# A hybrid diffusion block on one core: the early stages in another order

## The chip, the core and the metric

The kernel runs on one core of a Trainium2 chip. The metric is the device time in microseconds (us) of one execution. The engines are TensorE (PE), VectorE (DVE), ScalarE (ACT), GpSimd (POOL, hardly used here) and SyncE (SP, which issues the weight transfers). Everything is float32; products of the wide kind are made from a high and a low part in a reduced format (fp32r), three matmuls for one.

## What is computed

One layer over 256 latent tokens and 256 context tokens of width 2048. Cut to what the early stages and their neighbours need:

```python
m  = split(silu(c) @ w_ada + b_ada, 6)             # modulation; the same with c_ctx
h  = rmsnorm(x, g_mix) * (1 + scale) + shift       # for latent and for context tokens
p  = h @ w_in                                      # context: only keys, values, LRU input
# Hyena filter, from 256 positions:
f  = sin(freq * (z @ w1 + b1)); f = sin(freq * (f @ w2 + b2)); taps = (f @ w3) * window
taps = taps * rsqrt(sum(taps * taps) + eps); spectrum = rfft(taps)
# three token mixers on the columns of p:
#   windowed grouped-query attention, Hyena long convolution, RG-LRU in both directions
x  = x + gate * merge(mixers) @ w_out
# then: modulated norm, grouped top-2 mixture of 16 experts, gated residual, final norm
```

## The kernel before

Channels lie on the 128 partitions, tokens in the free dimension. `norm_x` holds both streams, 16 tiles of channels by 2 x 256 tokens. Weights come as chunks of 128 x 2048 (1 MB) into `ring`, eight slots, issued by SP in the order in which PE uses them; `ring_out` counts chunks that PE is done with, and a load into a slot waits until the count says that the slot is free (`load`, L331). Each engine has its own program, written out by hand, and goes through it in order; they meet at semaphores.

**Modulation.** A panel of w_ada is four chunks, 16 matmuls of 512 columns into bank 6 of PSUM (`ada_panel`). ACT copies the row (`ada_copy`, L900), PE turns it (`ada_turn`, L437), DVE adds the bias (`ada_add`, L1159 and L1161). Panels 0 to 3 are the shift, 4 to 7 the scale of the first norm. A panel's copy waits for the turn of the one before. The first eight panels stand at the start; two more stand with the wide panels, six with the narrow ones.

**Between the first eight panels** stand: the squares of both streams (DVE, 16 times 512 columns, L1171) with 16 matmuls that sum them over partitions (`mean_squares`), root (L913), reciprocal (L1222), the normalising of `norm_x` (32 instructions, L1190); and the Hyena filter: two small matmuls with sines (`filter_input`, `reduced`), taps in four banks of PSUM (`filter_taps`, windowed on DVE at L1200, squared at L1202), their sums and differences (L1205, L1209), the spectrum (`filter_spectrum`, copied by ACT), twice, and the norm of the taps (`filter_norm`).

**Wide panels.** The 1024 columns of w_in that both streams need are two panels of four chunks. With the last modulation known, DVE scales and shifts `norm_x` (L1259), ACT rounds it to a high part (`both_hi`, L960), DVE takes the low part (`both_split`, L1254). A weight chunk is split in the same way: high part on ACT (`wide_split`, L950), low part on DVE (`early_low`, L1240). For each of 4 k-tiles of a chunk and 4 blocks of columns PE makes three matmuls of 512 columns:

```python
mm(PS[:, c, :], wl, high, start=kt == 0, stop=False)
mm(PS[:, c, :], wh, low, start=False, stop=False)
last = mm(PS[:, c, :], wh, high, start=False, stop=kt == KT - 1)
```

After each wide panel one modulation panel follows, and ACT and DVE copy two banks each to `kvx` (`evacuate`).

**Narrow panels.** Six panels for the latent tokens alone, each followed by a modulation panel; the mixers' work is woven in after each chunk (`weave_mixers`). The first nine slots of it hold the LRU gates: PE, then sigmoid, tanh, exponential and square root on ACT with table loads between, then products and scans on DVE (L1313 to L1330), back to PE. At the end of a panel DVE copies bank 0 (L1423, counted by `nar_dve`) and ACT bank 1 (L1037, `nar_act`); the next panel waits for both. Merge, output projection and experts follow in the same order of queues.

Of the kernel before, what the change touches and what calls it, by code (L numbers as in the profile page):

```python
# [22 lines left out]
P = 128  # L23
D = 2048
# [31 lines left out]
HIGH_AGE = (2, 2, 5, 3, 3, 3, 3, 3)  # L56
MAC_LOAD = (6, 8, 10, 12, 14, 16, 17, 19)
# [56 lines left out]
def build(nc, w_ada, w_in, w_br, w_out, w_exp, x_t, ctx_t, params, consts, lru_w, windows, filt_in, filt_w, out):  # L114
    with ExitStack() as ctx:
# [53 lines left out]
        taps = pr_flat[:, 0:2048].rearrange("p (n d c) -> p n d c", n=2, d=2)  # L169
        tapsum = pr_flat[:, 2048:4096].rearrange("p (n d c) -> p n d c", n=2, d=2)  # L170
# [39 lines left out]
        def early_hi(n):  # L210
# [54 lines left out]
            sq_ready norm_mm norm_root norm_ready h_ready  # L265
            arg_mm arg_ready sin_ready tap_mm tapsum_ready spec_mm spec_copied tnorm_mm tnorm_root
            kv_dve kv_act nar_dve nar_act
# [13 lines left out]
         sq_ready, norm_mm, norm_root, norm_ready, h_ready,  # L281
         arg_mm, arg_ready, sin_ready, tap_mm, tapsum_ready, spec_mm, spec_copied, tnorm_mm, tnorm_root,
         kv_dve, kv_act, nar_dve, nar_act,
# [43 lines left out]
        def _(sp):  # L327
# [85 lines left out]
        def _(pe):  # L413
# [8 lines left out]
            def ada_panel(a, turn, slot0):  # L422

                pe.wait_ge(ada_copied, START + a)
                for q in range(4):
                    chunk(turn, slot0 + q)
                    for k in range(4):
                        last = mm(PS[32 * k:32 * k + 32, 6, :], silu_c[:, 4 * q + k, :], ring[:, slot0 + q, k, :],
                                  start=q == 0, stop=q == 3, tile_position=(0, 32 * k))
                    last.then_inc(ring_out, 1)  # L430

# [60 lines left out]
            def filter_input(i):  # L492
                if i == 0:
                    pe.wait_ge(in_filt, 16)
                    mm(PS[0:FILTER_HIDDEN, 4, 0:T], fin[0:33, 256:320], fin[0:33, 0:256]).then_inc(arg_mm, 1)
                else:
                    pe.wait_ge(sin_ready, 1)
                    mm(PS[0:FILTER_HIDDEN, 3, 0:T], fin[0:64, 320:384], fh[0:64, :]).then_inc(arg_mm, 1)

            def mean_squares():  # L500
                for kt in range(KT):
                    pe.wait_ge(sq_ready, kt + 1)
                    mm(PS[:, 5, :], ones, sq[:, kt % 2], start=kt == 0, stop=kt == KT - 1).then_inc(norm_mm, 1)

            def filter_taps(o):
# [3 lines left out]
                for u in range(4):  # L509
                    nt, d = u // 2, u % 2  # L510
                    if o:
                        pe.wait_ge(spec_copied, u + 1)
                    mm(PS[:, u, :], fh[0:64, nt * P:(nt + 1) * P],
                       fw3[0:64, (2 * o + d) * 512:(2 * o + d + 1) * 512]).then_inc(tap_mm, 1)

            def filter_spectrum(o):
                pe.wait_ge(tapsum_ready, o + 1)
                for u in range(4):
                    cs, kk = u // 2, u % 2
                    for nt in range(2):  # L520
                        last = mm(PS[:, u, :], dft[:, nt, cs * T + kk * P:cs * T + (kk + 1) * P],
# [3 lines left out]
            def filter_norm():  # L525
                for o in range(2):
                    for c in range(CT):
                        last = mm(PS[:, 4, 4 * o + c:4 * o + c + 1], tsum[:, o, c * P:(c + 1) * P], ones[:, 0:1])
                last.then_inc(tnorm_mm, 1)

            pe.wait_ge(silu_ready, 1)
            for a in range(ADA_FIRST):
                ada_panel(a, a // 2, 4 * (a % 2))
                if a == 0:
                    pe.wait_ge(in_con, 16)
                ada_turn(a)
                if a == 0:
                    mean_squares()
                if a in (1, 2):
                    filter_input(a - 1)  # L540
                if a in (3, 5):
# [1349 lines left out]
```

## Time and profile before

| | |
|---|---|
| Median of 3 runs | 1513.09 us (1512.97 to 1514.02) |
| Profiled execution, its own time | 1513.24 us |
| Its span, first to last instruction | 1511.5 us |
| PE busy | 1387.9 us, 92% |
| DVE busy | 756.6 us, 50% |
| ACT busy | 397.8 us, 26% |
| HBM read | 430.93 MB, 286 GB/s over the span |

A share over the whole span says little where stages differ. So the rows further down are read by stretch: for each stretch the busy time of every engine, the TensorE clock that was granted (1.00 is 2.4 GHz, 0.50 is 1.2 GHz) and the share of time in which the 16 DMA engines moved data. Times in them are us from the start of the span.

### The profile page before, as it was taken

To read this page: it belongs to the slowest core of one execution; us is meant where nothing else is said; L and a number is where in the kernel's file an instruction comes from. 1 tells how busy PE (TensorE), PEld (TensorE's weight loads), DVE (VectorE), ACT (ScalarE), POOL (GpSimd) and SP (SyncE) were. 2 spreads that over 40 slices of the span, in tenths; PEclk is the share of its full clock that TensorE was granted. 3 is DMA by queue.
4 is the path that set the end of the run, shared out by engine and by line. 5 is a ranking of instruction groups with operands and counts; after the bars stand their busy time and mean duration, and the time that the engine had idled before them with its cause. 6 is when DMAs were issued, how large, how long until landed. Compare 5 with 4: busy or idle time off the path is not lost.

```text
span 1511.5 us, 21896 instructions
## 1 busy us (share of the span) xinstructions
PE 1387.9 (92%) x8892; PEld 1003.9 (66%) x8892; DVE 756.6 (50%) x1253; ACT 397.8 (26%) x413; POOL 0.2 (0%) x4
## 2 busy tenths in 40 slices
PE   4788999889999999999999979969999998999986
PEld 1226777768887888999999979944444443434433
DVE  1746328685666645676676756572222222313315
ACT  0114227635443233233333333230000000000001
POOL 0000000000000000000000000000000000000000
PEclk9889999999999999999999989969999999999998
DMA  9995436455555349777776775507999999999992
GB/s 373 421 364 230 192 110 252 171 220 227 223 223 200 114 162 394 273 263 276 271 273 253 272 283 193 172 23 309 421 420 422 420 421 420 421 421 420 422 421 122
DMA packets 59565, 434.16 MB, mean 287 GB/s; under 512 B 6624, under 2 KB 6688, under 8 KB 7456
## 3 DMA queue, kind: packets, MB, share of 16 engines
q1 hardware_dynamic: 58176, 421.55, 70.0%
q10 hardware_dynamic: 1312, 11.50, 1.8%
q8 instruction: 58, 0.95, 0.3%
q14 instruction: 19, 0.16, 0.0%
HBM read 430.93 MB, written 2.10 MB: 286 GB/s over the span
## 4 chain that ended last, share of the span: by engine, by line
PE 78%; DVE 9%; DMA 8%; ACT 3%; issue 2%; SPq 0%; ACTq 0%; DVEq 0%
PE ps L417 76%; DMA ring<-w_exp 5%; DMA norm_x<-ctx_t 2%; DMA lru_m<-w_exp 2%; DVE norm_x L1190 1%; DVE ring_r L1240 1%; DVE kvx L1715 1%; ACT arena L986 0%; PE ps L615 0%; DVE kvx L1739 0%; PE ps L437 0%; DVE arena L1328 0%; DVE arena L1316 0%; DVE arena L1313 0%; DVE arena L1322 0%
## 5 line engine op out<-in xcount | busy, mean ns | idle before, releaser
L417 PE MATMUL ps<-norm_x_r,ring_r 128*128 128x256 f32 x1408 | 407.1, 289 | 22.9 <-DVE proj L1423 14.4
L417 PEld LDWEIGHTS ps<-norm_x_r,ring_r 128*128 128x128 f32 x1408 | 272.4, 193 | 27.5 <-DVE proj L1423 16.1
L417 PE MATMUL ps<-norm_x_r,arena_r 128*128 128x256 f32 (+1 forms) x1120 | 236.5, 290 | 0.0
L417 PEld LDWEIGHTS ps<-norm_x_r,arena_r 128*128 128x128 f32 x1120 | 184.3, 192 | 2.5
L1470 DVE TENSOR_TENSOR ring_r<-ring,arena_r 128x2048 fp32r<-128x2048 f32 x52 | 118.9, 2289 | 120.7 <-ACT arena_r L1056 96.6
L417 PE MATMUL ps<-norm_x_r,spare_r 128*128 128x256 f32 x736 | 139.9, 283 | 0.0
L417 PE MATMUL ps<-ring,arena 128*64 128x512 f32 x512 | 116.0, 597 | 6.5 <-ACT arena L1130 5.3
L1056 ACT ACTIVATE arena_r<-ring 128x2048 fp32r<-128x2048 f32 x42 | 80.2, 1912 | 152.8 <-PE ps L417 145.6
L417 PEld LDWEIGHTS ps<-norm_x_r,spare_r 128*128 128x128 f32 x736 | 116.8, 191 | 0.6 <-issue 0.5
L417 PE MATMUL ps<-arena_r,proj_r 128*128 128x256 f32 (+1 forms) x576 | 108.5, 297 | 4.8 <-DVE kvx L1715 4.8
L417 PEld LDWEIGHTS ps<-arena_r,proj_r 128*128 128x128 f32 x576 | 86.0, 192 | 27.2 <-issue 19.5
L417 PE MATMUL ps<-ring,silu_c 128*32 128x512 f32 x576 | 71.8, 636 | 18.9 <-DMA ring<-w_ada 10.2
L417 PE MATMUL ps<-proj_r,ring_r 128*128 128x256 f32 (+1 forms) x256 | 80.7, 315 | 6.2 <-DVE ring_r L1240 4.5
L417 PEld LDWEIGHTS ps<-ring,arena 128*64 128x64 f32 x512 | 37.8, 136 | 67.7 <-issue 64.8
L417 PE MATMUL ps<-norm_x_r,proj_r 128*128 128x256 f32 (+1 forms) x352 | 80.9, 313 | 0.0
L1706 DVE TENSOR_TENSOR proj_r<-ps,proj_r 128x512 fp32r<-128x512 f32 x32 | 22.1, 691 | 103.8 <-ACT proj_r L1134 103.8
L417 PE MATMUL ps<-proj_r,arena_r 128*128 128x256 f32 (+1 forms) x320 | 64.7, 294 | 0.0
L417 PE MATMUL ps<-arena_r 128*128 128x256 f32 (+1 forms) x240 | 62.6, 315 | 0.7 <-DVE arena_r L1668 0.7
L417 PEld LDWEIGHTS ps<-norm_x_r,proj_r 128*128 128x128 f32 x352 | 60.3, 202 | 3.1 <-issue 0.5
L1673 DVE COPY spec<-ps 128x512 f32<-128x512 f32 x24 | 16.6, 691 | 90.7 <-PE ps L417 90.7
L417 PE MATMUL ps<-ring,norm_x 128*64 128x512 f32 x256 | 57.8, 596 | 3.5 <-DMA ring<-w_exp 3.5
L417 PEld LDWEIGHTS ps<-arena_r 128*128 128x128 f32 x240 | 41.8, 193 | 28.7 <-issue 27.3
(287 smaller groups left out, 2127.8 us busy)
## 6 DMA issues: line engine op xcount, KB each, us to landing
ring<-w_exp SPq DMA_DIRECT2D x128, 1024.0 KB, 21.0
ring<-w_in SPq DMA_DIRECT2D x80, 1024.0 KB, 4.9
ring<-w_ada SPq DMA_DIRECT2D x72, 1024.0 KB, 9.5
norm_x<-w_exp SPq DMA_DIRECT2D x32, 1024.0 KB, 18.7
ring<-w_br SPq DMA_DIRECT2D x16, 1024.0 KB, 4.8
ring<-w_out SPq DMA_DIRECT2D x16, 1024.0 KB, 4.8
con<-w_exp SPq DMA_DIRECT2D x16, 1024.0 KB, 19.6
lru_m<-w_exp SPq DMA_DIRECT2D x16, 1024.0 KB, 21.5
```

The lines of the kernel that those rows point to most:

```text
L417: return pe.matmul(o, l, r, start=start, stop=stop, **kw)
L1056: f(w_hi[HIGH_OF[slot]], ring[:, slot], ACT.Copy).then_inc(split_hi, 1)
L1190: last = dve.tensor_tensor(norm_x[:, s, kt, :], norm_x[:, s, kt, :], rbc[:, s * T:(s + 1) * T], ALU.mult)
L1240: dve.tensor_tensor(ring_r[:, slot, k:k + 2], ring[:, slot, k:k + 2], high[:, k:k + 2], ALU.subtract).then_inc(early_split_lo, 1)
L1470: dve.tensor_tensor(ring_r[:, slot], ring[:, slot], w_hi[HIGH_OF[slot]], ALU.subtract).then_inc(split_lo, 1)
L1673: dve.tensor_copy(xg[to][:, 2 * v:2 * v + 2, :], PS[:, 6 + v % 2, :].rearrange("p (f t) -> p f t", f=2)).then_inc(acc_done, 1)
L1706: dve.tensor_tensor(yg_lo[n % 2], PS[:, 4 + n % 2, :], yg_hi[n % 2], ALU.subtract).then_inc(dn_split, 1)
L1715: last = dve.scalar_tensor_tensor(out=x, in0=PS[:, 6 + v_ % 2, f * T:(f + 1) * T], scalar=mod[:, 5 * KT + 2 * v_ + f, 0:1], in1=x, op0=ALU ...
```

## The change

The modulation panels are taken in the order 0, 4, 1, 5, 2, 6, 3, 7: each two of them give shift and scale of a quarter of the channels. After each two stands one chunk of the first wide panel, the last one directly behind the third. SP's list of loads is written out (`EARLY_LOADS`), with each wide chunk's load put ahead of one to two loads that are used before it; it also waits for the context's landing ahead of the fifth chunk. ACT issues the filter's inputs ahead of the streams'.

The filter now begins first and has its PSUM in banks 4 and 5, with a wait for each to come free; the four banks 0 to 3 belong to the wide panel from its first chunk on. Squares are taken by ACT, two tiles at a time, and added up by DVE, so that two matmuls sum them. Squares of taps go to ACT as well. Normalising and scaling are one instruction (`scalar_tensor_tensor` with the scale and the reciprocal root); the shift is added in the making of the high part (ACT) and of the low part (DVE), so `norm_x` never holds the shifted value. In the narrow panels ACT copies both banks. Some scratch tensors move to other places.

```diff
+ADA_ORDER = (0, 4, 1, 5, 2, 6, 3, 7)
+ADA_AT = (0, 4, 8, 12, 17, 21, 26, 30)
+WIDE_AT = (16, 25, 34, 35, 40, 41, 42, 43)
+EARLY_LOADS = [*range(14), 16, 14, 15, *range(17, 23), 25, 23, 24, *range(26, 32), 34, 32, 33, 35]
...
-        taps = pr_flat[:, 0:2048].rearrange("p (n d c) -> p n d c", n=2, d=2)
-        tapsum = pr_flat[:, 2048:4096].rearrange("p (n d c) -> p n d c", n=2, d=2)
+        taps = spare[:, :].rearrange("p (n d c) -> p n d c", n=2, d=2)
+        tapsum = lru_m[:, :, :].rearrange("p u m -> p (u m)").rearrange("p (n d c) -> p n d c", n=2, d=2)
...
-        sq = arena[:, 0:1024].rearrange("p (b t) -> p b t", b=2)
-        rbc = arena[:, 1024:1536]
-        tsq = arena[:, 1536:3584].rearrange("p (n d c) -> p n d c", n=2, d=2)
-        tsum = arena[:, 3584:4608].rearrange("p (o c) -> p o c", o=2)
+        sq = [arena[:, 1024 * b:1024 * b + 1024].rearrange("p (s k t) -> p s k t", s=2, k=2) for b in range(5)]
+        rbc = mac[:, 0]
+        late = CONST_AT["idft"][0]
+        tsq = con[:, late:late + 2048].rearrange("p (n d c) -> p n d c", n=2, d=2)
+        tsum = [con[:, late + 2048:late + 2560], mac[:, 1]]
...
-            for s in range(RING):
-                load(0, s, w_ada[s], first=True)
-            with sp.Fori(1, T_WIDE) as i:
-                for s in range(RING):
-                    load(i, s, w_ada[i * RING + s])
-            with sp.Fori(0, 8) as i:
+            source = {at + q: w_ada[4 * a + q] for at, a in zip(ADA_AT, ADA_ORDER) for q in range(4)}
+            source.update({at: w_in[q] for q, at in enumerate(WIDE_AT[:4])})
+            for at in EARLY_LOADS:
+                if at == 4:
+                    sp.wait_ge(in_ctx, 16)
+                load(at // RING, at % RING, source[at], first=at < RING)
+            for s in range(4):
+                load(T_WIDE, 4 + s, w_ada[4 * ADA_FIRST + s])
+            with sp.Fori(1, 8) as i:
...
             def mean_squares():
-                for kt in range(KT):
-                    pe.wait_ge(sq_ready, kt + 1)
-                    mm(PS[:, 5, :], ones, sq[:, kt % 2], start=kt == 0, stop=kt == KT - 1).then_inc(norm_mm, 1)
+                pe.wait_ge(sq_added, 7)
+                for k in range(2):
+                    last = mm(PS[:, 0, :], ones, sq[4][:, :, k, :], start=k == 0, stop=k == 1)
+                last.then_inc(norm_mm, 1)
...
-                    if o:
-                        pe.wait_ge(spec_copied, u + 1)
-                    mm(PS[:, u, :], fh[0:64, nt * P:(nt + 1) * P],
+                    if u >= 2:
+                        pe.wait_ge(tap_used, 4 * o + u - 1)
+                    elif o:
+                        pe.wait_ge(spec_copied, u + 3)
+                    mm(PS[:, 4 + u % 2, :], fh[0:64, nt * P:(nt + 1) * P],
...
             def filter_norm():
+                pe.wait_ge(tsum_ready, 2)
+                pe.wait_ge(spec_copied, 8)
...
+            def wide_chunk(n, turned=None):
+                i, q = n // 4, n % 4
+                slot = WIDE_AT[n] % RING
+                for k in range(4):
+                    kt = 4 * q + k
+                    if k % 2 == 0:
+                        pe.wait_ge(early_split_lo, 2 * n + k // 2 + 1)
+                    if i == 0:
+                        pe.wait_ge(both_low, 2 * (kt + 1))
+                    high, low = both_hi[kt // 8][:, kt % 8], norm_r[:, :, kt, :]
+                    for c in range(4):
+                        wh, wl = wide_hi[n % 2][:, k, c * P:(c + 1) * P], ring_r[:, slot, k, c * P:(c + 1) * P]
+                        mm(PS[:, c, :], wl, high, start=kt == 0, stop=False)
+                        mm(PS[:, c, :], wh, low, start=False, stop=False)
+                        last = mm(PS[:, c, :], wh, high, start=False, stop=kt == KT - 1)
+                    if k == 0 and turned is not None:
+                        ada_turn(turned)
+                last.then_inc(ring_out, 1)
+            filter_input(0)
             pe.wait_ge(silu_ready, 1)
+            ada_panel(0, 0, ADA_AT[0], weave=lambda q: filter_input(1) if q == 1 else None)
+            filter_taps(0)
+            pe.wait_ge(in_con, 16)
+            ada_turn(0)
+            filter_spectrum(0)
+            filter_taps(1)
+            mean_squares()
+            ada_panel(1, 0, ADA_AT[1])
+            filter_spectrum(1)
+            ada_turn(1)
+            ada_panel(2, 0, ADA_AT[2])
+            ada_turn(2)
+            ada_panel(3, 0, ADA_AT[3])
+            wide_chunk(0, turned=3)
+            filter_norm()
+            ada_panel(4, 0, ADA_AT[4])
+            ada_turn(4)
+            ada_panel(5, 0, ADA_AT[5])
+            wide_chunk(1, turned=5)
+            ada_panel(6, 0, ADA_AT[6])
+            ada_turn(6)
+            ada_panel(7, 0, ADA_AT[7])
+            wide_chunk(2, turned=7)
+            wide_chunk(3)
+            ada_panel(ADA_FIRST, T_WIDE, 4)
             pe.wait_ge(tnorm_root, 1)
+            pe.wait_ge(kv_dve, 2)
+            pe.wait_ge(kv_act, 2)
+            wide_chunk(4)
+            wide_chunk(5, turned=ADA_FIRST)
+            wide_chunk(6)
+            wide_chunk(7)
+            ada_panel(ADA_FIRST + 1, T_WIDE + 1, 4)
...
+            act.dma_start(fin[0:64, :], filt_in).then_inc(in_filt, 16)
+            act.dma_start(fw3[0:64, :], filt_w).then_inc(in_fw3, 16)
             act.dma_start(con[:, 0:late], consts[:, 0:late]).then_inc(in_con, 16)
+            act.dma_start(win.rearrange("p d n c -> p (d n c)"), windows).then_inc(in_win, 16)
             act.dma_start(hl.rearrange("p k t -> p (k t)"), x_t).then_inc(in_x, 16)
             act.dma_start(hc.rearrange("p k t -> p (k t)"), ctx_t).then_inc(in_ctx, 16)
-            act.dma_start(fin[0:64, :], filt_in).then_inc(in_filt, 16)
-            act.dma_start(fw3[0:64, :], filt_w).then_inc(in_fw3, 16)
-            act.dma_start(win.rearrange("p d n c -> p (d n c)"), windows).then_inc(in_win, 16)
...
+            def pair_squares(j):
+                if j >= 4:
+                    act.wait_ge(sq_added, max(j - 4, 1))
+                f(sq[j % 4], norm_x[:, :, 2 * j:2 * j + 2, :], ACT.Square).then_inc(sq_ready, 1)
+            def tap_squares(o):
+                act.wait_ge(taps_ready, o + 1)
+                if o:
+                    act.wait_ge(tsum_ready, 1)
+                f(tsq, taps, ACT.Square).then_inc(tsq_ready, 1)
+            def spectrum_copy(o, u):
+                act.wait_ge(spec_mm, 4 * o + u + 1)
+                f(spec[:, u, o, :], PS[:, 4 + u % 2, :], ACT.Copy).then_inc(spec_copied, 1)
+            def shifted_high(kt):
+                act.wait_ge(h_scaled, 2 * (kt + 1))
+                for s, b in ((0, 1), (1, 0)):
+                    f(both_hi[kt // 8][:, kt % 8, s], norm_x[:, s, kt, :], ACT.Identity,
+                      bias=mod[:, kt, b:b + 1]).then_inc(both_high, 1)
+            def wide_split(n):
+                turn, slot = WIDE_AT[n] // RING, WIDE_AT[n] % RING
+                act.wait_ge(ring_in[slot], (turn + 1) * 16)
+                if n >= 2:
+                    act.wait_ge(ring_out, WIDE_AT[n - 2] + 1)
+                else:
+                    act.wait_ge(tap_mm, 8)
+                f(wide_hi[n % 2], ring[:, slot], ACT.Copy).then_inc(early_split_hi, 1)
+            filter_sin(0)
+            filter_sin(1)
+            early_copy(0)
+            act.wait_ge(in_x, 16)
+            act.wait_ge(in_ctx, 16)
+            for j in range(4):
+                pair_squares(j)
+            tap_squares(0)
+            for u in range(4):
+                pair_squares(4 + u)
+                spectrum_copy(0, u)
+            act.wait_ge(in_con, 16)
+            act.wait_ge(norm_mm, 1)
+            f(rbc, PS[:, 0, :], ACT.Sqrt, bias=con_("eps"), scale=1.0 / D).then_inc(norm_root, 1)
+            early_copy(1)
+            tap_squares(1)
+            for u in range(4):
+                spectrum_copy(1, u)
+            for kt in range(4):
+                shifted_high(kt)
+            early_copy(2)
+            wide_split(0)
+            early_copy(3)
+            for kt in range(4, 8):
+                shifted_high(kt)
+            act.wait_ge(tnorm_mm, 1)
+            f(small[:, 0:8], PS[:, 4, 0:8], ACT.Sqrt, bias=con_("eps")).then_inc(tnorm_root, 1)
+            act.wait_ge(lam_exp, 1)
+            f(small[:, 24:32], small[:, 16:24], ACT.Exp, scale=-1.0).then_inc(lam_exp, 1)
+            early_copy(4)
+            wide_split(1)
+            early_copy(5)
+            for kt in range(8, 12):
+                shifted_high(kt)
+            early_copy(6)
+            wide_split(2)
+            early_copy(7)
+            for kt in range(12, 16):
+                if kt == 14:
+                    wide_split(3)
+                shifted_high(kt)
...
-                f(proj[:, 4 * i + 2:4 * i + 4, :], PS[:, 1, :].rearrange("p (s t) -> p s t", s=2), ACT.Copy).then_inc(nar_act, 1)
+                for h, taken in ((0, nar_first), (1, nar_second)):
+                    f(proj[:, 4 * i + 2 * h:4 * i + 2 * h + 2, :], PS[:, h, :].rearrange("p (s t) -> p s t", s=2), ACT.Copy).then_inc(taken, 1)
...
+            def add_squares():
+                for j in range(1, 8):
+                    dve.wait_ge(sq_ready, j + 1)
+                    if j > 1:
+                        dve.wait_ge(sq_added, j - 1)
+                    dve.tensor_tensor(sq[4], sq[0] if j == 1 else sq[4], sq[j % 4], ALU.add).then_inc(sq_added, 1)
...
+                    dve.tensor_tensor(taps[:, nt, d, :], PS[:, 4 + u % 2, :], win[:, d, nt, :], ALU.mult).then_inc(tap_used, 1)
+                dve.wait_ge(tap_used, 4 * o + 4)
                 if o:
                     dve.wait_ge(spec_mm, 4)
+                dve.tensor_tensor(tapsum[:, :, 0, :], taps[:, :, 0, :], taps[:, :, 1, :], ALU.add).then_inc(taps_ready, 1)
                 dve.tensor_tensor(tapsum[:, :, 1, :], taps[:, :, 0, :], taps[:, :, 1, :], ALU.subtract).then_inc(tapsum_ready, 1)
+            def tap_energy(o):
+                dve.wait_ge(tsq_ready, o + 1)
+                step.done(dve.tensor_tensor(tsum[o], tsq[:, 0, 0, :], tsq[:, 0, 1, :], ALU.add))
+                step.done(dve.tensor_tensor(tsum[o], tsum[o], tsq[:, 1, 0, :], ALU.add))
+                dve.tensor_tensor(tsum[o], tsum[o], tsq[:, 1, 1, :], ALU.add).then_inc(tsum_ready, 1)
...
+            def shifted_low(kt):
+                dve.wait_ge(both_high, 2 * (kt + 1))
                 for s, b in ((0, 1), (1, 0)):
+                    dve.scalar_tensor_tensor(out=norm_r[:, s, kt, :], in0=norm_x[:, s, kt, :], scalar=mod[:, kt, b:b + 1],
+                                             in1=both_hi[kt // 8][:, kt % 8, s], op0=ALU.add, op1=ALU.subtract).then_inc(both_low, 1)
+            def streams(q):
+                dve.wait_ge(ada_added, START + 2 * q + 2)
+                a = modA[:, 4 * q:4 * q + 4, :]
+                step.done(dve.tensor_scalar(a, mod[:, KT + 4 * q:KT + 4 * q + 4, :], 1.0, None, ALU.add))
+                g = par_("g_mix").rearrange("p (k b) -> p k b", b=2)
+                step.done(dve.tensor_tensor(a, a, g[:, 4 * q:4 * q + 4, :], ALU.mult))
+                for kt in range(4 * q, 4 * q + 4):
+                    for s, b in ((0, 1), (1, 0)):
+                        dve.scalar_tensor_tensor(out=norm_x[:, s, kt, :], in0=norm_x[:, s, kt, :], scalar=modA[:, kt, b:b + 1],
+                                                 in1=rbc[:, s * T:(s + 1) * T], op0=ALU.mult, op1=ALU.mult).then_inc(h_scaled, 1)
+                    if kt > 4 * q:
+                        shifted_low(kt - 1)
+                    if kt == 14:
+                        early_low(3)
+                shifted_low(4 * q + 3)
+            reduced(0, 1, "fb1")
+            reduced(1, 2, "fb2")
+            filter_windowed(0)
+            early_add(0)
+            add_squares()
+            tap_energy(0)
+            filter_windowed(1)
+            dve.wait_ge(norm_root, 1)
+            step.done(dve.reciprocal(rbc, rbc))
+            early_add(1)
+            streams(0)
+            early_add(2)
+            early_low(0)
+            early_add(3)
+            streams(1)
+            tap_energy(1)
+            early_add(4)
+            early_low(1)
+            early_add(5)
+            streams(2)
+            early_add(6)
+            early_low(2)
+            early_add(7)
+            streams(3)
+            dve.wait_ge(tnorm_root, 1)
+            step.done(dve.reciprocal(small[:, 8:16], small[:, 0:8]))
...
-                dve.wait_ge(ring_out, used(T_NAR + i, 4))
-                dve.tensor_copy(proj[:, 4 * i:4 * i + 2, :], PS[:, 0, :].rearrange("p (s t) -> p s t", s=2)).then_inc(nar_dve, 1)
```

## Rows read from the trace of the kernel before

**Rows 1.** all cores: span and mean granted clock

```profile
core 0: 1511.5 us, clock 0.970
```

**Rows 2.** the chain that ended last: start, length, what

```profile
2.78 24.88 DMA norm_x<-ctx_t
```

**Rows 3.** busy time by stage: stretch, PE, PEld, DVE, ACT, POOL, clock, DMA, GB/s

```profile
64.00:129.30 65.30, 48.40 (x213) 18.80 (x213) 29.46 (x55) 15.73 (x22) 0.00 (x0) 0.82 0.86 345
...
129.30:175.00 45.70, 45.69 (x196) 37.45 (x198) 32.67 (x78) 14.61 (x18) 0.00 (x0) 0.95 0.39 152
...
175.00:222.90 47.90, 47.90 (x233) 37.38 (x236) 11.02 (x13) 9.14 (x8) 0.00 (x0) 1.00 0.45 175
...
312.50:470.00 157.50, 156.78 (x1142) 133.10 (x1143) 103.05 (x214) 63.26 (x92) 0.00 (x0) 0.98 0.57 220
```

**Rows 4.** timeline of PE: start, length, instruction, idle time before it

```profile
22.17 1.94 PE L417 MATMUL ps<-ring,silu_c 128*32 128x512 f32 x8 [5.45 <-DMA ring<-w_ada]
...
46.57 3.64 PE L417 MATMUL ps<-ring,silu_c 128*32 128x512 f32 x32
...
71.10 7.19 PE L417 MATMUL ps<-kvx,proj 64*128 64x512 f32 x8
...
85.98 7.13 PE L417 MATMUL ps<-proj,con 128*128 128x512 f32 x16 [0.74 <-DVE proj L1209]
...
118.03 1.84 PE L417 MATMUL ps<-con,arena 128*128 128x1 f32 x16
...
129.87 0.63 PE L417 MATMUL ps<-norm_x_r,proj_r 128*128 128x512 f32 x1
...
130.30 0.63 PE L417 MATMUL ps<-proj_r 128*128 128x512 f32 x1
...
133.84 0.40 PE L417 MATMUL ps<-proj_r 128*128 128x512 f32 x1
...
134.07 0.39 PE L417 MATMUL ps<-proj_r,ring_r 128*128 128x512 f32 x1
...
270.53 0.58 PE L417 MATMUL ps<-norm_x_r,ring_r 128*128 128x256 f32 x1 [8.90 <-DVE proj L1423]
...
312.48 0.58 PE L417 MATMUL ps<-norm_x_r,ring_r 128*128 128x256 f32 x1 [5.49 <-DVE proj L1423]
```

**Rows 5.** timeline of DVE

```profile
48.73 3.35 DVE L1222 RECIPROCAL arena<-arena 128x512 f32<-128x512 f32 x1 [3.28 <-ACT arena L913]
...
53.64 1.32 DVE L1184 SCALAR_TENSOR_TENSOR proj<-proj 64x256 f32<-64x256 f32 x3
...
81.27 1.22 DVE L1205 TENSOR_TENSOR proj<-proj 128x1024 f32<-128x1024 f32 x1
...
127.83 2.35 DVE L1240 TENSOR_TENSOR ring_r<-ring,proj_r 128x1024 fp32r<-128x1024 f32 x2
...
311.73 0.69 DVE L1423 COPY proj<-ps 128x512 f32<-128x512 f32 x1
```

**Rows 6.** timeline of ACT

```profile
46.72 1.28 ACT L913 ACT_TABLE_LOAD   x1 [21.95 <-PE ps L417]
...
48.02 0.69 ACT L913 ACTIVATE arena<-ps,con 128x512 f32<-128x512 f32 x1
...
124.40 1.91 ACT L950 ACTIVATE proj_r<-ring 128x2048 fp32r<-128x2048 f32 x1 [0.29 <-issue]
...
223.85 2.00 ACT L942 ACTIVATE norm_x_r<-proj_r 128x1024 fp32r<-128x1024 f32 x2
...
307.58 0.58 ACT L1037 ACTIVATE proj<-ps 128x512 f32<-128x512 f32 x1
```

**Rows 7.** DMA issues, 0 to 200 us: size of one, us to landing

```profile
ring<-w_in SPq DMA_DIRECT2D x9, 1024.0 KB, 4.9
```

**Rows 8.** busy time and granted clock, two short stretches of 2 us

```profile
66.00:68.00 2.00, 0.00 (x0) 0.00 (x0) 1.83 (x8) 0.00 (x0) 0.00 (x0) 0.50 0.99 414
...
78.00:80.00 2.00, 2.00 (x13) 0.47 (x16) 1.64 (x2) 0.00 (x0) 0.00 (x0) 0.50 1.01 422
```

More of the change, by code:

```diff
@@ L532, in _ @@
[L532 to L541, printed above, removed]
-                    filter_taps((a - 3) // 2)
-                if a in (4, 6):
-                    filter_spectrum((a - 4) // 2)
-                if a == 6:
-                    filter_norm()
@@ L549, in _ @@
-            pe.wait_ge(spec_copied, 8)
-            pe.wait_ge(tnorm_root, 1)
-            for i in range(2):
-                if i:
-                    pe.wait_ge(kv_dve, 2)
-                    pe.wait_ge(kv_act, 2)
-                for q in range(4):
-                    if i and q == 1:
-                        ada_turn(ADA_FIRST)
-                    for k in range(4):
-                        kt = 4 * q + k
-                        if k % 2 == 0:
-                            pe.wait_ge(early_split_lo, 2 * (4 * i + q) + k // 2 + 1)
-                        if i == 0:
-                            pe.wait_ge(both_low, kt + 1)
-                        high, low = both_hi[kt // 8][:, kt % 8], norm_r[:, :, kt, :]
-                        for c in range(4):
-                            wh, wl = wide_hi[q % 2][:, k, c * P:(c + 1) * P], ring_r[:, q, k, c * P:(c + 1) * P]
-                            mm(PS[:, c, :], wl, high, start=kt == 0, stop=False)
-                            mm(PS[:, c, :], wh, low, start=False, stop=False)
-                            last = mm(PS[:, c, :], wh, high, start=False, stop=kt == KT - 1)
-                    last.then_inc(ring_out, 1)
-                ada_panel(ADA_FIRST + i, T_WIDE + i, 4)
@@ L955, in evacuate @@
                     f(kvx[:, 4 * i + c, :, :], PS[:, c, :].rearrange("p (s t) -> p s t", s=2), ACT.Copy).then_inc(kv_act, 1)
-            wide_split(0)
-            for kt in range(KT):
-                act.wait_ge(h_ready, kt + 1)
-                f(both_hi[kt // 8][:, kt % 8], norm_x[:, :, kt, :], ACT.Copy).then_inc(both_high, 1)
-                if kt in (1, 11, 15):
-                    wide_split({1: 1, 11: 2, 15: 3}[kt])
             wide_split(4)
@@ L1185, in reduced @@
                 dve.tensor_scalar(a, a, 3.1415925, -3.1415925, ALU.min, ALU.max).then_inc(arg_ready, 1)
-            def normalise_streams():
-                for kt in range(KT):
-                    for s in range(2):
-                        last = dve.tensor_tensor(norm_x[:, s, kt, :], norm_x[:, s, kt, :], rbc[:, s * T:(s + 1) * T], ALU.mult)
-                last.then_inc(norm_ready, 1)
             def filter_windowed(o):
@@ L1215, in _, with early_add @@
             dve.tensor_scalar(small[:, 56:64], par_("sink"), -1.0, None, ALU.mult).then_inc(lam_exp, 1)
[L1217 to L1232 removed]
+            def early_add(j):
+                ada_add(ADA_ORDER[j], j)
             def early_low(n):
[L1236 removed]
+                slot = WIDE_AT[n] % RING if n < 8 else n % 4 if n < 32 else (n - 32) % RING
                 high = wide_hi[n % 2] if n < 8 else early_hi(n - 8)
@@ L1241, in early_low @@
                                       ALU.subtract).then_inc(early_split_lo, 1)
-            dve.wait_ge(ada_added, START + ADA_FIRST)
-            dve.wait_ge(norm_ready, 1)
-            def scale_gain(first, gain, cols):
-                step.done(dve.tensor_scalar(modA[:, :, 0:cols], mod[:, first:first + KT, 0:cols], 1.0, None, ALU.add))
-                g = par_(gain).rearrange("p (k b) -> p k b", b=2 if cols == 2 else 1)
-                step.done(dve.tensor_tensor(modA[:, :, 0:cols], modA[:, :, 0:cols], g, ALU.mult))
```

131 lines of the change are left out of this document (34 added, 97 removed).

## The prediction

> **What bounds the kernel now.** I read the whole first: one core, mean granted clock 0.97 [rows 1]; the profiled execution took 1513.24 us with a span of 1511.5. The sums go against 1513.2; the median of the runs is 1513.09, 0.15 lower, so nothing is converted. About 0.2% (3 us) is what can be told from no change.
>
> The chain of waits starts with the transfer of the context, which lands at 2.8 + 24.9 = 27.7 us [rows 2]. The stages [rows 3] say the rest. From 64 to 129.3 PE is busy 48.4 of 65.3 us, DMA 0.86: a stage of weight arrival and waits. From 129.3 to 222.9 PE has no idle time, with DMA at 0.39 and 0.45: this is the two wide panels and two modulation panels, bound by PE. From 312.5 on PE is again full until 470. Between 222.9 and 312.5 PE waits twice for DVE's copy of a narrow panel (8.90 and 5.49 us [rows 4]). So work with idle transfers stands behind transfers with idle PE. The change moves half of that PE work forward.
>
> **Prices** (us). Matmuls [rows 4]: a modulation panel 3.64; one chunk of it 0.9 at the full clock, 1.94 at half; four taps 3.6 to 7.19; a spectrum 7.13; the filter norm 1.84; a turn some 0.7 (four transposes of 128 columns, where 512 columns are 7.13 / 8 = 0.89); a wide matmul starts every 0.23 at 2.4 GHz and every 0.43 at 1.2 GHz, so a wide chunk (48) is 10.9 or 20.6. DVE [rows 5]: 0.69 for 512 columns, 1.22 for 1024, 0.44 for a fused operation on 256, reciprocal 3.35, one chunk's low part 2.35. ACT [rows 6]: 1.91 for a chunk's high part, 1.0 for 1024 columns, table load 1.28. A 1 MB chunk lands 4.9 after an issue into an idle queue [rows 7]; otherwise each takes 1.05 MB / 422 GB/s = 2.5 us, the rate of the full stretch [rows 8].
>
> **Part 1, squares and filter first.** Sixteen mean-square matmuls become two: some 16 us of PE saved, but ahead of the chain's end PE had idle time, so I credit none of it apart. The new order: context lands after four chunks (4.2 MB) and 7.1 MB of inputs (the sizes stand in the arrays' shapes), 11.3 MB / 0.42 = 26.9 us after the first issues, about 29.4. The queue of SP now waits for it before chunk 4: that chunk lands at 34.4 and chunk 11 at 51.8. On PE: panel 0 ends at 24.1 (its last chunk comes at 22.2 as before [rows 4], half clock), taps 30.9, windowing and the two tap sums (0.69 + 1.22 + 1.22) 34.1, spectrum 43.5 (part of it at half clock). ACT squares eight blocks of 1.0 from 29.4, with tap squares (1.9) and spectrum copies (0.6) between; DVE adds seven times 1.22 and ends at 44.6. Tap energy (3 x 0.7) 46.8; the second taps in two banks need DVE to free a bank, 49.3; mean squares 51.1; panel 1 54.7; second spectrum 61.8; turn 62.5. Beside it root (1.28 + 0.69) and reciprocal (3.35) end at 56.5, hidden. The modulation of quarter 0 is known at 63, where before the wide panels, and what they need, began with the stage at 129.3.
>
> **Part 2, the woven stage.** A quarter is 16 fused operations of 0.44 plus small ones, 7.5 us on DVE; ACT's high parts keep pace. What is queued behind: the copy of panel 2 stands behind ACT's four shifted high parts (69.5), so panel 2, done at 66.1, is turned at 71.3 and panel 3 ends at 76.5. Wide chunk 0 (10.9, plus 0.7 for the turn and 2.0 for a start at half clock) ends at 90.1. Its turn lets DVE begin quarter 1 at 82.8, ended 90.3; tap energy 92.8 holds the filter norm, 94.6. Panel 4's first chunk (95.5) frees the load of wide chunk 1's weights, (ring_out 18), which stands in SP's queue ahead of two others that could have gone; transfers are idle from some 88. It lands at 100.4, the two behind it at 105.4. Panel 5 106.3; wide chunk 1, with 1.0 for the clock, 118.9. The same again: issue 119.8, landings 124.7 to 129.7; panel 7 130.6; wide chunk 2 with its turn 142.2; chunk 3 153.1 (its split and the last quarter, ended near 144, hide behind chunk 2); panel 8 3.6, which covers the bank evacuation (two copies of 0.69), 156.7; the second wide panel as before (its stage of 47.9 less a panel of 3.64 [rows 3, 4]) 44.2: **200.9 instead of 222.9, 22 us gained**. Bounds: if no load ever waited, chunk 35 would land at 34.4 + 31 x 2.5 = 112; panel 7, two wide chunks, panel 8 and the second panel follow: 180, gain 43. If each of the eight hand-overs between PE, ACT and DVE cost another 2 us, gain 6.
>
> The Trainium skill, ScalarE: Activation LUTs, section What ACT_TABLE_LOAD costs, puts a switch of function tables at about 2.66 us, a drain on top of the load. In this trace the load takes 1.28 and the square root behind it starts 1.30 after the load's start [rows 6]. By the page three switches on my chain (norm root, tap root, exponential) would add 4 us to a time near 1486; I keep the trace's price.
>
> **Part 3, narrow panels.** DVE's copy goes to ACT. At the end of narrow panel 1 DVE copies at 311.73, behind the scan, and PE starts at 312.48 at half clock; ACT had copied its half at 307.58 in 0.58 [rows 4, 5, 6]. With both on ACT (0.1 + 0.58 more) PE could start at 308.7 instead; panel 0 shows the same distance (start 270.53), 3.8 us. The mixers' chain between the two is started by PE's first chunk of panel 1, so it moves too: 7.6 in all. At the second place PE's idle time shrinks from 5.5 to under 2 us, so the clock stays up: 2.3 more. DVE then holds a rotation (low part 2.35, rotation 1.5), about 0.4 lost. **Gain 9.5.** Lower bound 0, if the low part of the next chunk, still behind the scan on DVE, is what PE waits for; upper 10. For the four panels after 312.5 the added 0.58 on ACT stands beside a modulation panel of 3.64 on PE: nothing, or 4 x 0.6 = 2.4 if ACT is late there.
>
> The rest (PE-bound to 470, then merge and experts) stands behind in order, its loads are limited by the same rings, and moves whole. **Sum: 1513.2 - 22 - 9.5 = 1481.7, forecast 1482.**
>
> **Rivals.** *A, arrival alone is the bound.* The hand-overs are shorter than I add them and the loads never starve: 1513.2 - 43 - 9.5 = 1461. For it: DMA is at 0.86 in the stage before, and PE's sum is small. Against: the in-order wait for ring_out 18 and 27 in SP's queue.
>
> *B, the narrow gain is not there.* PE waits for the low parts on DVE instead of the copy: 1513.2 - 22 - 0 = 1491.
>
> *C, the lower clock takes the woven stage, and it is slower.* In the stage before, the clock fell in an idle stretch of PE after 64 and was still 0.50 at 78 to 80, with PE busy since 71 on taps and a modulation panel [rows 4, 8]. If wide chunks 0 to 3 all run at 1.2 GHz, they cost 4 x 9.7 = 39 more; panels 2 to 8 at half clock 7 x 3.5 = 24; less the 3 counted and some 10 hidden behind loads: 50 us more, 1532. It is slower than before from 31.5 on, which is three chunks at half clock and one panel. Against: at 129.9 the wide matmuls started at 1.2 GHz and by 133.8 ran at 2.4 [rows 4]; nothing but wide matmuls ran between. The Trainium skill, TensorE: Matmul & The Clock Gate, section HAM oscillation, has a loop whose short bursts between waits for DMA each start at the low clock; modulation panels are such bursts, wide chunks are not.
>
> *D, hand-overs cost more than I gave* (semaphores, ACT's queue in its order), gain of part 2 near 10: 1494.
>
> **How the numbers follow.** Forecast 0.45 (own range 1473 to 1489), A 0.15, B 0.17, D 0.16, C 0.05, no net change 0.02 (D at its worst, with B: 1507 to 1516). Leaving out C and the ends of A and D, the range is 1463 to 1499. Faster 0.93, within 0.2% 0.02, slower 0.05.
>
> **What would show it.** In the profile of after: wide matmuls between about 76 and 90 us; the last evacuation of the wide panels (now 222.9) near 201; pitch 0.23 in most of the woven chunks, else C; DMA idle in stretches near 56, 88 and 113, else A; PE's waits naming ACT's proj copy, not DVE, in the narrow panels, with the start of narrow panel 2 some 30 us earlier than 312.5; if that wait names the low part, B. The forecast is wrong if the evacuation comes before 190 or after 212, or if something behind 312.5 gives the gain back.

## The result and the profile after

Measured: 1503.38 us in the median (1500.4 to 1504.93, four runs) against 1513.55 before; the ratio is 0.9927, 95% interval 0.9915 to 0.9938. The forecast was 1482, with 1463 to 1499 as its range. Faster was right; of the 31.5 us forecast 10.2 came, and the time lies outside the range.

The stages of the changed kernel, in the cuts of [rows 3] (stretch, PE, PEld, DVE, ACT, POOL, clock, DMA, GB/s):

```profile
28.50:64.00 35.50, 27.95 (x72) 9.84 (x72) 18.88 (x18) 17.09 (x19) 0.00 (x0) 0.81 0.81 326
64.00:129.30 65.30, 54.34 (x318) 28.78 (x316) 29.69 (x73) 20.98 (x37) 0.00 (x0) 0.92 0.81 331
129.30:175.00 45.70, 43.37 (x211) 31.20 (x212) 22.48 (x57) 14.19 (x17) 0.00 (x0) 0.96 0.92 371
```

PE now does 54 instead of 48 us of work between 64 and 129.3, and DMA is at 0.92 instead of 0.39 in the stretch behind: wide matmuls and transfers do lie side by side. The clock is 0.92, where it was 0.82.

Up to the end of the narrow panels 25.3 of the 31.5 us forecast were won. DVE's copy behind the second wide panel, then the turn of a modulation panel at the end of the narrow ones (first line before, second after), and the first token turns behind the output projection (third before, fourth after):

```profile
475.63 0.18 DVE L1159 TENSOR_REDUCE small<-ps 128x8 f32<-128x32 f32 x1
...
1008.71 1.10 PE L746 MATMUL ps<-con,norm_x 128*128 128x128 f32 x4
```

```profile
205.35 1.29 DVE L1370 COPY kvx<-ps 128x512 f32<-128x512 f32 x2 [15.12 <-PE ps L425]
...
450.33 0.18 DVE L1235 TENSOR_REDUCE small<-ps 128x8 f32<-128x32 f32 x1
...
1000.12 1.11 PE L777 MATMUL ps<-con,norm_x 128*128 128x128 f32 x4
```

The first fence is the timeline of the kernel before, the second that of the changed one. At the copy (222.9 before [rows 3]) the changed kernel leads by 17.5 us; at the end of the narrow panels by 25.3; at the token turns by 8.6. So 16.7 us are lost between 450 and 1000, in a stretch whose code the change does not touch: the prediction had named this as a sign that it would be wrong. PE's waits there, 560 to 1000 us, changed kernel (engine, line, what it waited for: us in total, times, longest):

```profile
PE ps L425 <- issue: 9.7, 4, 3.0
PE ps L425 <- DVE spec_r L1579: 7.8, 1, 7.8
...
```

The 7.8 us behind DVE are in the kernel before too. The four waits named issue are new. They stand at the two places where the merge's loop goes back to its start (timeline of PE, changed kernel):

```profile
664.87 0.95 PE L425 MATMUL ps<-con,arow 128*128 128x1 f32 x8
667.91 0.58 PE L425 MATMUL ps<-norm_x_r,ring_r 128*128 128x256 f32 x1 [2.09 <-issue]
...
673.38 0.79 PE L425 MATMUL ps<-norm_x_r,arena_r 128*128 128x256 f32 x2 [2.97 <-issue]
...
767.01 0.95 PE L425 MATMUL ps<-con,arow 128*128 128x1 f32 x8
...
769.65 0.58 PE L425 MATMUL ps<-norm_x_r,ring_r 128*128 128x256 f32 x1 [1.69 <-issue]
...
775.12 0.80 PE L425 MATMUL ps<-norm_x_r,arena_r 128*128 128x256 f32 x2 [2.97 <-issue]
...
869.06 0.95 PE L425 MATMUL ps<-con,arow 128*128 128x1 f32 x8
```

The same places in the kernel before go through without a gap:

```profile
688.70 0.95 PE L417 MATMUL ps<-con,arow 128*128 128x1 f32 x8
689.51 0.36 PE L417 MATMUL ps<-norm_x_r,ring_r 128*128 128x256 f32 x1
...
782.63 0.95 PE L417 MATMUL ps<-con,arow 128*128 128x1 f32 x8
...
876.56 0.95 PE L417 MATMUL ps<-con,arow 128*128 128x1 f32 x8
```

The eight small matmuls on `arow` end each pass. By them the lead is 23.8 us at the end of the first pass, 15.6 at the end of the second and 7.5 at the end of the third: the first return costs 8.2 us and the second 8.1, together 16.3 of the 16.7. Outside them 1.5 are lost ahead of the first return (25.3 to 23.8) and 1.1 won behind the loop (7.5 to 8.6).

The last matmuls of a pass end at 665.82; the next pass begins 2.1 us later, runs 2.5 us, and stands still again for 3.0. The wait list names no engine and no load that releases it. The granted clock falls as well; busy time and clock of the two stretches in the changed kernel:

```profile
665.00:675.00 10.00, 4.94 (x26) 4.57 (x25) 8.14 (x7) 3.71 (x2) 0.00 (x0) 0.60 0.58 213
767.00:777.00 10.00, 5.34 (x29) 4.96 (x28) 8.19 (x7) 3.71 (x2) 0.00 (x0) 0.62 0.58 213
```

and of the stretch around the same place before:

```profile
689.00:699.00 10.00, 10.00 (x85) 10.00 (x85) 8.13 (x7) 5.53 (x3) 0.00 (x0) 1.00 0.77 280
```

One more line differs, in the list of DMA queues, among those of kind instruction (packets, MB, share). Before, then after:

```profile
q8 instruction: 58, 0.95, 0.3%
```

```profile
q8 instruction: 75, 1.23, 0.3%
```

Seventeen packets more, eight or nine for each of the two returns. From 700 to 860 us the kernel before fetches no packet on this queue at all; the changed kernel fetches all the way. In the changed kernel a packet of this queue goes out within 1.2 us of the start of each of the four stops, at 664.7, 670.9, 766.9 and 772.9. The theory formed from that, F: PE's program reaches it in packets of 0.95 MB / 58 = 16 KB. PE keeps some of them. Before, the loop's body lay so that all of it was still there at each return; the change shortened PE's program ahead of the loop (14 matmuls of the mean squares went), the body now touches one packet more, and every return waits for its code. Which packets are kept no trace shows; that part stays a supposition. The rival R: the loop meets its loads, or ACT and DVE, in another phase, and the length of the program is nothing.

### The profile page after: what moved, and what is told of

Read it like the earlier page. It is cut to its first block, busy times and chain, and to the rows that moved or that the text cites. A ratio compares the mean times of both kernels' runs of the same rounds, so it can differ in the third digit from the quotient of the medians.

```text
span 1503.1 us, 21753 instructions
## 1 busy us (share of the span) xinstructions
PE 1379.9 (92%) x8864; PEld 1001.5 (67%) x8864; DVE 742.6 (49%) x1226; ACT 413.0 (27%) x443; POOL 0.2 (0%) x4
## 4 chain that ended last, share of the span: by engine, by line
PE 74%; DMA 11%; DVE 7%; ACT 4%; issue 3%; ACTq 0%; SPq 0%; DVEq 0%
PE ps L425 73%; DMA ring<-w_exp 7%; DMA norm_x<-ctx_t 2%; DMA lru_m<-w_exp 2%; DMA ring<-w_ada 1%; DVE ring_r L1297 1%; DVE kvx L1794 1%; ACT arena L1060 0%; PE ps L646 0%; PE ps L448 0%; DVE kvx L1818 0%; ACT arena L943 0%; DVE arena L1397 0%; DVE arena L1394 0%; DVE norm_x L1315 0%
## 5 line engine op out<-in xcount | busy, mean ns | idle before, releaser
L425 PE MATMUL ps<-norm_x_r,arena_r 128*128 128x256 f32 (+1 forms) x1120 | 241.4, 295 | 5.9 <-issue 5.9
L425 PEld LDWEIGHTS ps<-norm_x_r,arena_r 128*128 128x128 f32 x1120 | 188.9, 197 | 9.0 <-issue 6.5
```

The source lines that it names most:

```text
L425: return pe.matmul(o, l, r, start=start, stop=stop, **kw)
```

## Experiments

**1. Give PE's program its length back.** A float32 matmul is taken as four instructions: the profile counts two matmuls for each, and as many weight loads (21753 instructions in the changed kernel, 21809 in this run, 56 for 14). Fourteen tiny ones were put where PE waits for its first inputs; they compute nothing that is used.

```diff
-            filter_input(0)
             pe.wait_ge(silu_ready, 1)
+            for _ in range(14):
+                mm(PS[0:32, 7, 0:1], silu_c[:, 0, :], silu_c[:, 0, 0:1])
+            filter_input(0)
```

> The changed kernel plus 14 tiny matmuls (one column each) at the start of PE's program, where PE waits for inputs; they compute nothing that is used. They bring PE's program back to about the length it had before the merge loop. Theory F (fetch): the changed kernel loses some 15 us in the merge loop because PE's loop body lies differently in what is fetched as instructions, and is fetched anew in each pass (two pairs of waits named issue, 2.1 + 3.0 and 1.7 + 3.0 us, each followed by matmuls at 1.2 GHz). By it the issue waits in the merge loop go, instruction packets fall from 75 back to near 58, and the time is 1486 to 1492. Rival R (the loop's late start meets its loads or ACT and DVE in another phase): nothing about the length of PE's program matters, 1503.

Measured: 1486.63 (ratio to the kernel before 0.9811, interval 0.9795 to 0.9827). It is faster than the changed kernel by 16.8 us, with more to execute. This run has no wait named issue on PE up to 1000 us, and its queue of kind instruction is back at 58 packets, as before the change. Since the edit touches PE's program alone, that queue's count follows PE's program. The wide panels end at 206.88, 1.5 later than in the changed kernel, so the early stages did not win it. This is as F says. R is not yet out, as the 1.5 us are a shift of phase too.

**2. Put the kernel before into the bad position.** A packet is taken here to hold 256 instructions, which experiment 3 tries. If only the place within a packet counts, 56 fewer is then the same as 200 more: 50 tiny matmuls ahead of its first panel.

> The kernel before plus 50 tiny matmuls ahead of its first panel (4 instructions each with their weight loads: 200, which is 56 short of 256, the 16 KB of one instruction packet at 64 bytes each, an estimate). Nothing else changed. Theory F: if the position within a packet is what counts, this is the position of the changed kernel, and the kernel before gets the same issue waits in the merge loop: 1513 + 15 = 1526 to 1530. Rival R: 1513 to 1515, the pads being hidden behind the wait for the third and fourth chunk.

Measured: 1532.05 (ratio 1.0115, 1.0098 to 1.0132), 17 us slower than the 1514.8 of the kernel before, timed beside it; that is 2 above F's range. The copy of the wide panels moves by 1.5 us only (224.42). PE's waits in it from 560 on, and its instruction queue:

```profile
PE ps L417 <- issue: 10.7, 4, 3.5
...
q8 instruction: 76, 1.25, 0.3%
```

So the loss belongs to no computation of the change. The old kernel can be given it.

**3. A whole packet, half the pad, three quarters of a packet.** The same edit with 64, 7 and 45 tiny matmuls on the changed kernel: by the count, 256, 28 and 180 instructions.

> The changed kernel plus 64 tiny matmuls: 256 instructions by the estimate of 4 each, one whole packet of 16 KB. If the position within a packet decides, the loop lies as in the changed kernel and the issue waits are back: 1503 to 1507 (the pads themselves partly hidden). If a longer program, or any pad at the start, is what helped in e1, 1487 to 1490.

> The changed kernel plus 7 tiny matmuls (28 instructions by the estimate of 4 each). It places the edge: either the waits are gone as with 14 (1487) or still there as with none (1503). Theory F allows either and nothing between; a time half way would speak against a fixed edge.

> The changed kernel plus 45 tiny matmuls (180 instructions by the estimate). The loop's body has 768 matmuls of two instructions, some 1,600 with the rest, 6.3 packets of 256. If seven packets are what is kept, some 150 to 190 of 256 positions are free of waits: with good positions from 28 to 56 on, 180 is still good or just over the edge. Good: 1488 to 1490. Bad: 1505 to 1507.

Measured: with 64, 1505.54 (0.9944, 0.9927 to 0.996), 76 packets and four issue waits of 9.8 us together; with 7, 1485.6 and 58 packets; with 45, 1486.3 and 58 packets. The two good ones have two runs each (45 came out below the 1488 to 1490 expected of a good position), and the distance of 19 us to the bad one is far above their spread (1483.25 to 1489.34). With 0 and 256 bad and 28, 56 and 180 good, the pattern fits a period of one packet. A longer program as such is no help: 64 is bad where 45 is good. Where the two edges lie exactly was not tried. R falls with these: the wide panels end at 204.6 in the bad kernel with 64, between 201.3 (7) and 206.9 (14), which are good; so phase does not sort them. In all thirteen traces of this case the slow returns and 75 or 76 packets go together, and so do 58 packets and no such waits.

The Trainium skill, Runtime: NRT & Kernel Launch, section Instruction fetch mechanics, says that an engine's instructions come in blocks of 16 KiB, 256 instructions, by a DMA queue of its own, that TensorE's memory for them has 128 KiB, and that a taken branch whose target lies outside the current window of two blocks has to fetch it before it can go on. The runs agree on the block (0.95 MB / 58, and the period above), and, where a return is slow, on the branch (9.7 us of waits at two returns). On the window they differ: this loop, of 768 matmuls of two instructions and some more, is about 6.3 blocks by estimate, and the kernel before goes back over it with no packet from 700 to 860 us, so for PE more than two blocks are kept. How many exactly no run here shows. The loop stays whole in most of the positions tried and not in all.

**4. The narrow panels alone, from both sides.** In the changed kernel DVE copies bank 0 again (`e3`); in the kernel before ACT copies both banks (`e4`, shown, with lines shortened at the three dots):

```diff
-                f(proj[:, 4 * i + 2:4 * i + 4, :], PS[:, 1, :]...).then_inc(nar_act, 1)
+                for h, taken in ((0, nar_dve), (1, nar_act)):
+                    f(proj[:, 4 * i + 2 * h:4 * i + 2 * h + 2, :], PS[:, h, :]...).then_inc(taken, 1)
...
-                dve.wait_ge(ring_out, used(T_NAR + i, 4))
-                dve.tensor_copy(proj[:, 4 * i:4 * i + 2, :], PS[:, 0, :]...).then_inc(nar_dve, 1)
```

> The changed kernel, but in the narrow panels DVE copies bank 0 as before. By my step for the narrow panels (measured between the two traces: 7.5 to 8.4 us of lead won there) the time is 1503 + 8 = 1511. If the lead came from elsewhere (the earlier start of the stage), 1503.

> The kernel before, with only one part of the change: ACT copies both banks of a narrow panel. If that part alone carries the gain of the narrow panels and is kept to the end, 1513 - 8 = 1505, with no issue waits in the merge loop. If it is given back behind, 1513.

Measured: 1512.1 (0.9988, 0.9978 to 0.9997), 8.7 slower than the changed kernel; and 1505.55 (0.9942, 0.9926 to 0.9959), 9.2 faster than the kernel before. The part is worth the same at both ends, and all of it reaches the end of the kernel. PE's timeline in the changed kernel, at the starts of narrow panels 1 and 2:

```profile
249.29 0.55 PE L425 MATMUL ps<-norm_x_r,ring_r 128*128 128x256 f32 x1 [5.18 <-ACT proj L1112]
...
288.31 0.35 PE L425 MATMUL ps<-norm_x_r,ring_r 128*128 128x256 f32 x1 [1.76 <-ACT proj L1112]
```

The waits were 8.90 and 5.49 for DVE [rows 4] and are 5.18 and 1.76 for ACT; after the second the first matmul takes 0.35, not 0.58, as at the full clock.

**5. The order of the loads.** From here on every kernel has the 14 tiny matmuls of experiment 1 and is compared with its 1486.6.

```diff
-EARLY_LOADS = [*range(14), 16, 14, 15, *range(17, 23), 25, 23, 24, *range(26, 32), 34, 32, 33, 35]
+EARLY_LOADS = [*range(36)]
```

> e1 (the changed kernel with 14 tiny matmuls ahead, 1486.6), with SP's early loads in the order of use: the wide chunk's load no longer stands ahead of two panel chunks. My prediction held that this order leaves transfers idle near 56, 88 and 113 us. Theory A (starved loads): the loads of the panel chunks behind go out earlier and the last of the wide panels' evacuations comes 3 to 8 us sooner: 1479 to 1484. Rival (the hand-overs between PE, ACT and DVE are the bound, and the wide chunk's own landing, split and low part come later): no change or up to 4 us slower, 1487 to 1491.

Measured: 1482.05, 4.6 faster. Its four runs (1480.75 to 1482.75) lie below all eight runs of the three well-placed kernels with the old order (1483.25 to 1489.34). The trace shows the reason less clearly. The wide panels end at 201.54 instead of 206.88, and the DMA share from 64 to 129.3 is 0.89 instead of 0.80; but with the old order the kernels with 7 and 45 tiny matmuls have 201.3 and 202.1, and 0.88 and 0.87. Part of this is the start of the stage, which moves from run to run: the first scaled tile is at 67.10 in experiment 1, at 64.6 and 64.5 in those two. The nearest pair is the kernel with 64 (first tile at 66.22, end of the wide panels at 204.6, share 0.83) and this one (66.31, 201.54, 0.89): some 3 us. To put a load ahead of two that could go at once gained nothing here and cost some 3 to 5 us.

**6. The filter norm later.**

```diff
             wide_chunk(0, turned=3)
-            filter_norm()
             ada_panel(4, 0, ADA_AT[4])
             ada_turn(4)
+            filter_norm()
```

(ACT's root and exponential go behind its copy of panel 5.)

> e1, with the filter norm's matmuls moved behind the turn of panel 4 and its two functions on ACT behind the copy of panel 5, so that PE no longer waits for the tap energy and the load of wide chunk 1 is freed sooner. By my step for wide chunk 0 (PE idle 1.7 us, matmuls 1.8, then the load behind it): 2 to 4 us faster, 1483 to 1485. If the transfers' landing is not what the woven stage waits for there: 1486 to 1487.

Measured: 1479.78, 6.8 faster, more than the 2 to 4 expected; the wide panels end at 198.33. SP's issues of wide chunk 1, in the changed kernel and then in this one:

```profile
97.78 0.33 SPq L336 DMA_DIRECT2D ring<-w_in  x1
```

```profile
89.12 0.33 SPq L336 DMA_DIRECT2D ring<-w_in  x1
```

The load goes out 8.7 us sooner. Of these, 3.6 are an earlier first scaled tile (63.93 instead of 67.55), which the norm does not touch; the other 5.0 are the norm's. It kept PE from panel 4, whose first chunk frees that load, by a wait of 1.74 and 1.87 of matmuls, and the panel behind it then took 5.34, where this run has 3.64. Two loads queue behind that of wide chunk 1.

**7. All three, with ACT's copy of panel 2 ahead of the third shifted high part.**

> e1 with the loads of e5, the norm of e7, and ACT's copy of panel 2 put ahead of the third shifted high part (PE waited 4.0 us for it). Together by the theory of starved loads and hand-overs 6 to 12 us: 1475 to 1481. By the rival of e5, 1481 to 1487.

Measured: 1475.17 (ratio 0.9746, 0.973 to 0.9763), the fastest kernel here: 28 us below the changed kernel, 39.8 below the one before. Its woven stage has PE at 57.7 and DMA at 0.98:

```profile
64.00:129.30 65.30, 57.65 (x362) 34.61 (x361) 35.36 (x86) 23.64 (x42) 0.00 (x0) 0.97 0.98 402
```

The parts of 5 and 6 add up to 11.4 us, the three together give 11.5. What the early copy adds was not separated; it adds little or the others overlap.

**8. Without SP's wait for the context.**

```diff
-                if at == 4:
-                    sp.wait_ge(in_ctx, 16)
```

> e8 without SP's wait for the context ahead of the fifth chunk; the weights then share the transfers with the streams from the start. The context landed at 29 to 32 us with the wait. By my step for the order of transfers it lands later (more bytes ahead of it, four to eight chunks more at 2.5 us, half of it shared: 5 to 10 us) and squares, norm and first modulation with it: 1478 to 1483. If that chain is covered by the panels, 1475.

Measured: 1484.87 (0.9803, 0.9786 to 0.9819), 9.7 slower than with the wait, past the upper expectation. The context's landing without the wait, and then with it (last column, us from issue):

```profile
norm_x<-ctx_t ACTq DMA_DIRECT2D x1, 2048.0 KB, 35.8
```

```profile
norm_x<-ctx_t ACTq DMA_DIRECT2D x1, 2048.0 KB, 28.0
```

It lands 7.8 us later, and the first scaled tile follows at 76.22 instead of 65.30. Holding weights back so that the streams land first is worth its wait in this kernel.

## Why the prediction was wrong, step by step

- **Part 1, filter and squares first.** The order of events was right, the times were late: the landing of the context, forecast for 29.4, was at 32.1 (issued at 4.77, 27.3 to land), and the first quarter of the modulation was known at 67.1, not 63.
- **Part 2, the woven stage.** Forecast: the evacuation at 200.9, 22 us gained. Measured 205.35, 17.5 gained, inside the bounds of 6 and 43. Right: wide chunks between panels at the full pitch (0.23 within the first one, from 81.4 on), the turn of panel 2 held up by ACT's high parts (a wait of 3.97), the load of wide chunk 1 held back (issue at 97.78, forecast 95.5) with transfers at 0.36 from 88 to 98. The start at half clock was paid too, in another place: panel 3, just before that chunk, took 5.97 instead of 3.64. So a modulation panel did start at the low clock behind a wait (3.97), as the prediction's last sentence on rival C has it, and the wide chunk behind it did not. The filter norm was sized rightly (wide chunk 0 to the end of the norm: 4.5 forecast, 3.6 measured); what the sum did not ask is what another place would be worth. Mis-sized: the landing of wide chunk 2's weights and of the two loads behind them. The sum put the issue at 119.8 into an idle queue, with landings from 124.7 to 129.7. It came at 121.27, with the transfers at 0.94 and 0.92 on either side of 122; there was no idle stretch near 113. ACT waited for the wide chunk until 128.43, PE for panel 7's last two chunks until 130.95 and 133.44:

```profile
128.43 1.91 ACT L970 ACTIVATE proj_r<-ring 128x2048 fp32r<-128x2048 f32 x1 [3.99 <-DMA ring<-w_in]
```

```profile
130.95 1.81 PE L425 MATMUL ps<-ring,silu_c 128*32 128x512 f32 x8 [3.95 <-DMA ring<-w_ada]
133.44 1.59 PE L425 MATMUL ps<-ring,silu_c 128*32 128x512 f32 x8 [0.67 <-DMA ring<-w_ada]
```

Panel 7 ended at 135.0 instead of 130.6. The stage had been 1.2 us late at the end of wide chunk 1 and was 4.4 late here; what follows kept its forecast length.
- **The table loads.** The sum took 1.28 us for a switch, from [rows 6], and the prediction speaks of three on its chain. There were two, as the taps' root needed none behind the norm's; and no drain shows, even where the load stands right between two functions:

```profile
96.48 0.27 ACT L998 ACTIVATE small<-ps,con 128x8 f32<-128x8 f32 x1 [5.01 <-PE ps L425]
96.77 1.28 ACT L1000 ACT_TABLE_LOAD   x1
98.06 0.21 ACT L1000 ACTIVATE small<-small 128x8 f32<-128x8 f32 x1
```

That the 1486.6 of experiment 1 is near the 1486 of the higher price is chance, as no drain is in the trace.

- **Part 3, narrow panels.** Forecast 9.5; measured 9.2 and 8.7. PE's wait names ACT's copy, as forecast; at the second place the clock stayed up, as forecast. In the one pair of traces the lead grew by 7.8 here (17.5 to 25.3). Narrow panel 2 started at 288.31, 24 us earlier than before and not some 30.
- **The step that failed: "the rest moves whole".** It was argued from order alone: behind 312.5 the same instructions follow in the same order, so they move. What moved them apart is where they lie in the instruction stream. The two returns of the merge's loop cost 16.3 us: 9.7 are waits, and the other 6.6 are matmuls around them at the lower clock (at the first return, of 256 columns, a start every 0.21 us until 677.2 and every 0.12 from there on). The sum without this failure is 1513.2 - 17.5 - 8.7 = 1487.0; with the program's length given back 1486.6 was measured. That it agrees to 0.4 us is in part chance, since in that run the wide panels ended 1.5 us later.
- **The rivals.** A (arrival alone) did not come; experiment 7 goes some way towards it. B and D fell (the narrow gain is there; the woven stage kept 17.5). C, the lower clock in the woven stage, fell: 0.92 against 0.82 before. None of the four looked behind 470 us, where the loss is; only the last sentence of the prediction left room for it. The trace of before held the hint: the list of queues shows instruction packets, and the second and third pass of a loop go by without any of them. A rival that reads the loop's room there would have been due. Its price could not be read from the trace of before: the 4.9 us of a transfer into an idle queue [rows 7] are for 1 MB, and that a return stops twice was not to be seen there.

## What to carry to other kernels

Any edit that adds or takes away instructions ahead of a loop can cost or win microseconds inside it: compare the instruction queue's packets and the waits named issue before crediting a gain or a loss to the edit itself, and time a kernel in a second position (a few tiny instructions where the engine is idle) when a result stops short of its sum. Where weights stream through a ring, a small piece of work can cost more than its own length by the load that it delays and the clock behind it (6.8 us here for 1.9 of matmuls). Loads that could go at once should not stand behind one that has to wait, but weights may well wait for the inputs on which the first chain depends.

## What had not been expected of the hardware

- A loop of about 1,600 instructions on TensorE (an estimate from its 768 matmuls) is fetched once or at each pass, by its place within 256 instructions: 58 packets against 75 or 76, and 17 to 19 us over two returns (the pairs of experiments 1 to 3).
- A return that has to fetch stops twice, 1.7 to 2.3 us and then 2.6 to 3.5 us, with 2.5 us of work between in the changed kernel; the clock granted over the 10 us around it is 0.60 and 0.62. Why it stops twice no run here shows.
- The instruction queue's share of the transfers is 0.3% either way. Its cost is waiting, and the shares show nothing of it.
